# First up steps and the mixer's first step by row tiles, with reordered norms

## The chip, the core and the metric

The kernel runs on one NeuronCore of a Trainium2 chip. It has a matrix engine (TensorE, PE in the profile, with its weight loads apart as PEld), VectorE (DVE), ScalarE (ACT), GpSimd (POOL) and SyncE (SP). GpSimd and SyncE mainly start DMAs here. The metric is the device time of one execution in microseconds. Every engine works through its own queue in order and waits on semaphores for the others.

## The reference, cut to what matters

Two transformer-like blocks on 256 rows of 1024 features (and, in the first layer, 256 context rows). The parts around the change are layer 1's differential attention with its convolutional FFN, and the second block:

```python
# first block, last layer (l = 1)
h_x = h_x + gm * rms_norm(yx, norm_g[l, 1])                       # yx: projection of the attention
fx = conv_ffn(modulate(rms_norm(h_x, norm_g[l, 2]), shf, scf),    # norm at place A
              ffn_w_up[l], ffn_conv_w[l], ffn_conv_b[l], ffn_w_down[l])
h_x = h_x + gf * rms_norm(fx, norm_g[l, 3])
# second block
x = x + token_mixer(rms_norm_2(x, norm_mix_g[l]), w_in[l], ...)   # norm at place B
x = x + squared_relu_mlp(rms_norm_2(x, norm_mlp_g[l]), w_up[l], w_down[l])   # norm at place C
return rms_norm_2(x, final_norm_g)

def rms_norm(x, g):
    y = x * lax.rsqrt(jnp.mean(x * x, axis=-1, keepdims=True) + EPS)
    return y * g
def modulate(xn, shift, scale):
    return xn * (1 + scale) + shift
```

Everything is float32.

## The kernel before

**Products in three parts.** To get nearly float32 precision out of the matrix engine's fp32r matmuls, each operand is split in a high part (rounded to fp32r) and a low part (the rest). A product is high x high + high x low + low x high (`three`). A weight unit is 128 partitions x 1024 numbers; four units (`SLOTS`) are a step. For each unit SyncE loads `raw`, ScalarE copies it to the high part `wh` (L1741) and VectorE subtracts to get `wl` (L2655); both engines' `split(units=...)` do that. `unit_used` tells that TensorE is through with a slot, `lo_done` that a unit is split. SyncE loads a raw slot again when its unit is split.

**Activations.** The residual `res` has two row tiles of 128 rows. A norm goes: ScalarE squares a row tile with a sum and takes the root (`norm_first` for tile 0, `norm_second` for tile 1 in two halves); VectorE takes the reciprocal and multiplies the row (`norm_rows`, into `xn`); TensorE transposes eight blocks of 128 x 128 per row tile against the identity; then scale and shift are applied by feature, which are partitions now (ScalarE for even blocks, VectorE for odd ones, into `normed`), ScalarE copies to the high part `uh` and VectorE makes the low part. At places A and C the low part stands in the columns 256 to 511 of `uh`, so that one 512-column matmul with a high weight block covers high x high and high x low; a second one with the low weight block has 256 columns. `step_features` does such a step: 4 units x 2 halves x 4 output tiles, 32 pairs of matmuls (L669 to L672). At place B the row tiles are the stationary operand and 512 weight columns stream (`mix_first`, by row tile already), with `ul` for the low part.

**Order around place A** (after layer 1's attention). `project_heads` gives the projection in PSUM, tile 0 first, tile 1 in two halves of columns. `finish_rows` on ScalarE squares the projection, on VectorE multiplies by the gate (`gate_y`), adds to the residual (`add_gated`), normalises (`norm_rows`), and then `prep` on both engines applies scale and shift by pairs of blocks over both row tiles. The units of the first up step are split in between, one at a time. On TensorE `turn_normed(ahead, first, second)` transposes tile 0's first four blocks, tile 0's other four, and then tile 1; ahead and between stand `keep_clock`'s identity matmuls: 5, 8 and 3 of them. An identity matmul is float32 and shows as two passes (L785). Then follow eleven up steps (L670), five loop turns of two and one more, and then the down projection (`project`), whose first activations are split by `start_late`. **Place B** has 5 and 12 identity matmuls around the transposes of tile 0; its first three units are split into buffers of their own (`first_unit`), and the gain is multiplied behind the transposes (`apply_tile`). **Place C** is like A with a plain residual (`add_plain` reads PSUM) and 0, 5 and 3 identity matmuls; eight up steps follow, four loop turns of two.

**PSUM** has two halves of four banks used in turn; `open_group` waits until the half is marked empty (`emptied`), which VectorE does (`tick`).

What sets the order is each engine's program, written out by hand.

Of the kernel before, what the change touches and what calls it, by code (L numbers as in the profile page):

```python
# [15 lines left out]
P = 128  # L16
D = 1024
# [167 lines left out]
def build(nc, a, out):  # L185
    ctx = ExitStack()
    with ctx:
# [161 lines left out]
        def turned_tile(half, f, c0, c1):  # L349
            return ps[:, half + f % 4, c0:c1]  # L350
# [268 lines left out]
        def _(pe):  # L619
# [39 lines left out]
            def step_features(fresh=False):  # L659
# [3 lines left out]
                for j in units(fresh):  # L663
# [91 lines left out]
            def turn_normed(ahead, first, second):  # L755


                halves = [open_group()]
                turned_norms[0] += 1

                def turn(half, t, f):
                    return pe.transpose(turned_tile(halves[half], f, t * P, (t + 1) * P), xn[:, t, f * P:(f + 1) * P], ident[:, :])

                n = 3 * turned_norms[0] - 2
                keep_clock(ps[:, halves[0] + 3, 384:TOK], ahead)
                pe.wait_ge(xn_vec, n)
                for f in range(4):
                    turn(0, 0, f)
                keep_clock(ps[:, halves[0] + 3, 384:TOK], first)
                halves.append(open_group())  # L770
                for f in range(4, KD):
                    turn(1, 0, f)
                keep_clock(ps[:, halves[0] + 3, 384:TOK], second)
                for f in range(KD):
                    if f % 4 == 0:
                        pe.wait_ge(xn_vec, n + 1 + f // 4)
                    mm = turn(f // 4, 1, f)
                    if f % 2:
                        mm.then_inc(turned, 1)

# [647 lines left out]
            step_features()  # L1428
            project(2, 6, half=True, apart=True)
            turned_norms[0] += 1  # L1430
            tiles_half = open_group()

            def turn_tile(t):


                n = 3 * turned_norms[0] - 2
                for f in range(KD):
                    if f == 0 or t and f == 4:
                        pe.wait_ge(xn_vec, n + (1 + f // 4 if t else 0))
                    mm = pe.transpose(ps[:, tiles_half + 2 * t + f // 4, (f % 4) * P:(f % 4 + 1) * P], xn[:, t, f * P:(f + 1) * P], ident[:, :])  # L1440
                    if f % 4 == 3:
                        mm.then_inc(turned, 1)

            def mix_first():
# [5 lines left out]
                s, low = S.next(), SLOTS * (turned_norms[0] - 1)  # L1450
                for t in range(2):
                    for j in range(SLOTS):
                        if t == 0:
                            pe.wait_ge(lo_done, s * SLOTS + (j + 1))
                        if j % 2 == 0:
                            pe.wait_ge(u_low, low + 2 * t + j // 2 + 1)
# [214 lines left out]
            def tile_apart(half, lh8, ll8, kt):  # L1671


                for c in range(2):
                    for j in range(SLOTS):
                        mm = three(ps[:, half + 2 + c, :], lh8[:, kt + j, P:2 * P], ll8[:, kt + j, P:2 * P],
                                   wh[:, j, c * 512:(c + 1) * 512], wl[:, j, c * 512:(c + 1) * 512], False, j == SLOTS - 1)
                        if c:
                            mm.then_inc(unit_used, 1)
                        elif j == SLOTS - 1:  # L1680
                            mm.then_inc(half_done, 1)

# [30 lines left out]
            turn_normed(0, 5, 3)  # L1713
            with pe.Fori(0, 4) as i:
                S.enter(i, 2)
                G.enter(i, 2)
                step_features(fresh=True)
                step_features()
            S.leave(4)
            G.leave(4)  # L1720
# [4 lines left out]
        def _(act):  # L1725
# [134 lines left out]
            def prep():  # L1860
# [3 lines left out]
                for q in range(SLOTS):  # L1864
                    if q % 2 == 0:
                        hb = group_full()
                    else:
                        act.wait_ge(turned, Q.next() + 1)
                    f = 2 * q
                    T.mark(act.activation(normed[:, f, :], turned_tile(hb, f, 0, SEQ), ACT.Identity,  # L1870
                                          scale=acol[:, 0, f:f + 1], bias=shift(0, f)), act_own)
                    halves[0] += 1
                    T.settle()
                    act.wait_ge(u_half, halves[0])
                    T.mark(act.activation(pair_of(uh, q), pair_of(normed, q), ACT.Copy), u_high)
                    if q in (1, 2):
                        split(units=range(1 + q, 2 + q))
# [257 lines left out]
            def finish_rows():  # L2135
# [10 lines left out]
                wait_residual(0)  # L2146
                norm_first()
# [3 lines left out]
                split(units=range(0, 1))  # L2151
                for _ in norm_second():
                    pass
                split(units=range(1, 2))
# [205 lines left out]
            prep()  # L2360
# [20 lines left out]
            def split_first(units):  # L2381


                act.wait_ge(lo_done, (S_MIX - 1) * SLOTS + 1)
# [4 lines left out]
            def tile_highs(t):  # L2389

                cols = slice(t * P, (t + 1) * P)
                for b in range(2):
                    halves[0] += 1
                    act.wait_ge(u_half, halves[0])
# [1586 lines left out]
```

## Time and profile before

| | |
|---|---|
| median of 3 timed runs | 1782.68 us (1782.07 to 1782.8) |
| the profiled execution's own time | 1780.91 us |
| its span, first to last instruction | 1779.0 us |
| TensorE busy | 1746.6 us |
| VectorE busy | 1189.8 us |
| ScalarE busy | 855.7 us |
| granted TensorE clock, mean | 0.997 |

The span is what the trace covers; positions below are in microseconds from its start. A busy time is the sum of instructions as the profiler gives them. A matmul's duration holds its way through the array, so starts, not durations, tell the rate of a row of them. Place A lies at 1123 to 1151, B at 1319 to 1343, C at 1585 to 1608.

### The profile page before, as it was taken

How to read it: one execution, taken by the hardware profiler on the slowest of the kernel's cores; microseconds unless marked ns; L12 is line 12 of the kernel's file. 1: busy time of each engine (PE TensorE's matmuls, PEld its weight loads, DVE VectorE, ACT ScalarE, POOL GpSimd, SP SyncE). 2: the span in 40 equal slices, each digit the busy share in tenths (PEclk: the TensorE clock that was granted, in tenths of full speed). 3: DMA queues.
4: the chain of work that ended last, by engine and by line, in shares of the span. 5: the costliest groups of instructions: out<-in, count | busy, mean ns of one | idle time of the engine just before them, and what ended most of it. 6: DMA issues, size and time to landing. Idle time of an engine off the chain costs nothing.

```text
span 1779.0 us, 25139 instructions
## 1 busy us (share of the span) xinstructions
PE 1746.6 (98%) x9243; PEld 1458.5 (82%) x9243; DVE 1189.8 (67%) x1574; ACT 855.7 (48%) x1247; POOL 85.3 (5%) x160
## 2 busy tenths in 40 slices
PE   7999999999999999999999999899999999999998
PEld 6778788787688888888888888788889987878887
DVE  4867767676377688644357667677775696776665
ACT  5334333342456433333345556677664646654454
POOL 3010001101000110000000000000001000000000
PEclk9999999999999999999999999999999999999999
DMA  9645545545265476432323222455656554547663
GB/s 330 231 142 157 168 146 177 159 141 168 90 240 189 125 231 186 129 99 82 118 88 102 83 72 84 151 175 185 198 176 205 161 163 143 187 143 215 188 193 126
DMA packets 155406, 282.38 MB, mean 159 GB/s; under 512 B 12924, under 2 KB 86772, under 8 KB 155185
## 3 DMA queue, kind: packets, MB, share of 16 engines
q1 hardware_dynamic: 138672, 223.69, 39.9%
q0 software_dynamic: 16640, 57.42, 11.0%
q8 instruction: 62, 1.02, 0.2%
q14 instruction: 32, 0.25, 0.0%
HBM read 276.83 MB, written 4.23 MB: 158 GB/s over the span
## 4 chain that ended last, share of the span: by engine, by line
PE 85%; DVE 6%; ACT 3%; issue 3%; DMA 1%; SPq 1%; DVEq 0%; ACTq 0%
PE ps L632 24%; PE ps L634 24%; PE ps L633 24%; PE ps L670 3%; DVE wl L2655 2%; PE ps L669 1%; PE ps L957 1%; ACT wh L1741 1%; PE ps L964 1%; PE ps L1264 1%; SPq L539 1%; DMA raw<-in_ffn_w_up 1%; PE ps L1243 1%; DVE arena L3172 1%; PE ps L914 1%
## 5 line engine op out<-in xcount | busy, mean ns | idle before, releaser
L2655 DVE TENSOR_TENSOR wl<-raw,wh 128x1024 fp32r<-128x1024 f32 (+1 forms) x381 | 444.1, 1180 | 317.4 <-ACT wh L1741 315.9
L1741 ACT ACTIVATE wh<-raw 128x1024 fp32r<-128x1024 f32 (+2 forms) x377 | 383.3, 1026 | 547.3 <-PE ps L634 486.5
L632 PE MATMUL ps<-wh,uh 128*128 128x512 f32 (+1 forms) x772 | 289.6, 375 | 1.2 <-ACT arena L2452 1.1
L633 PE MATMUL ps<-wl,uh 128*128 128x512 f32 (+1 forms) x772 | 282.2, 366 | 0.0
L634 PE MATMUL ps<-wh,ul 128*128 128x512 f32 (+1 forms) x772 | 282.2, 366 | 0.0
L632 PE MATMUL ps<-uh,wh 128*128 128x512 f32 (+2 forms) x752 | 262.5, 349 | 0.7 <-ACT arena L1908 0.7
L633 PE MATMUL ps<-ul,wh 128*128 128x512 f32 (+2 forms) x752 | 259.6, 345 | 0.0
L634 PE MATMUL ps<-uh,wl 128*128 128x512 f32 (+2 forms) x752 | 259.6, 345 | 0.0
L632 PE MATMUL ps<-wh,ah 128*128 128x512 f32 x584 | 229.4, 393 | 1.2 <-DVE al L2935 1.2
L634 PE MATMUL ps<-wh,al 128*128 128x512 f32 x584 | 227.4, 389 | 0.0
L633 PE MATMUL ps<-wl,ah 128*128 128x512 f32 x584 | 227.3, 389 | 0.0
L670 PE MATMUL ps<-uh,wh 128*128 128x512 f32 x608 | 213.7, 398 | 4.4 <-DVE spare L2677 4.2
L2716 DVE SCALAR_TENSOR_TENSOR arena<-arena,cvec 128x1024 f32<-128x1024 f32 x140 | 173.7, 1282 | 8.2 <-DMA arena<-in_ada_w 1.0
L632 PEld LDWEIGHTS ps<-wh,uh 128*128 128x128 f32 x772 | 145.6, 189 | 32.4 <-issue 6.7
L633 PEld LDWEIGHTS ps<-wl,uh 128*128 128x128 f32 x772 | 145.7, 189 | 24.9 <-issue 2.4
L634 PEld LDWEIGHTS ps<-wh,ul 128*128 128x128 f32 x772 | 145.5, 188 | 23.9
L632 PEld LDWEIGHTS ps<-uh,wh 128*128 128x128 f32 (+1 forms) x752 | 142.0, 189 | 22.2 <-issue 3.5
L634 PEld LDWEIGHTS ps<-uh,wl 128*128 128x128 f32 (+1 forms) x752 | 142.0, 189 | 17.5
L633 PEld LDWEIGHTS ps<-ul,wh 128*128 128x128 f32 (+1 forms) x752 | 142.1, 189 | 16.7
L669 PE MATMUL ps<-uh,wl 128*128 128x256 f32 x532 | 148.6, 279 | 0.0
L670 PEld LDWEIGHTS ps<-uh,wh 128*128 128x128 f32 x608 | 113.9, 189 | 31.4 <-issue 4.7
L632 PEld LDWEIGHTS ps<-wh,ah 128*128 128x128 f32 x584 | 109.7, 188 | 25.7 <-issue 3.6
(387 smaller groups left out, 2079.0 us busy)
## 6 DMA issues: line engine op xcount, KB each, us to landing
raw<-in_ffn_w_up SPq DMA_DIRECT2D x176, 256.0 KB
arena<-in_ada_w POOLq DMA_DIRECT2D x80, 512.0 KB, 4.3
raw<-in_w_in SPq DMA_DIRECT2D x60, 512.0 KB
raw<-in_ret_w_in SPq DMA_DIRECT2D x48, 512.0 KB
raw<-in_ffn_w_down SPq DMA_DIRECT2D x40, 512.0 KB
raw<-in_ret_w_out SPq DMA_DIRECT2D x32, 512.0 KB
raw<-in_w_up SPq DMA_DIRECT2D x32, 512.0 KB
raw<-in_w_down SPq DMA_DIRECT2D x32, 512.0 KB
```

Source lines behind the costliest of these rows:

```text
L539: sp.dma_start(o.rearrange("p (k z n) -> p k z n", k=2, z=2)[:, :, z, :], v[:, :, c:c + 256]).then_inc(first_loaded[i % 8], 16)
L632: pe.matmul(o, lh, rh, start=first, stop=False)
L633: pe.matmul(o, lh, rl, start=False, stop=False)
L634: return pe.matmul(o, ll, rh, start=False, stop=last)
L669: pe.matmul(ps[:, hb + m, 0:SEQ], ll, uh[:, f, 0:SEQ], start=False, stop=False)
L670: mm = pe.matmul(ps[:, hb + m, :], lh, uh[:, f, :], start=f == 0, stop=f == KD - 1)
L914: mm = pe.matmul(ps[32 * x:32 * x + 32, half + 3, 0:256], select[:, c, :], sums[q][:, c, x * 256:(x + 1) * 256], start=c == 0, stop=c == 1)
L957: mm = pe.matmul(o, qkt[:, 2 + f, k * P:(k + 1) * P], qkt[:, f, 0:n], start=f == 0, stop=f == 1)
L964: mm = pe.matmul(ps[:, half + t % 2, :], v0[:, c:c + P], vres[:, k, :], start=n == 0, stop=n == len(reads[t]) - 1)
L1741: T.mark(act.activation(wh[:, j, 0:size], raw[:, j, 0:size], ACT.Copy), hi_done)
L2655: T.mark(vec.tensor_tensor(wl[:, j, 0:size], raw[:, j, 0:size], wh[:, j, 0:size], ALU.subtract), lo_done)
L2716: ins = vec.scalar_tensor_tensor(out=o, in0=w, scalar=c32[:, k, c:c + 1], in1=o, op0=ALU.mult, op1=ALU.add)
```

## The change

All of it lies at the three places and at the end of layer 1's up steps.

- The identity matmuls of `keep_clock` at the three places go.
- A and C: the first up step is a new `step_tiles`: per unit it works on one row tile at a time, each pair with 256 columns (high and low of that tile) for the high weight block and 128 for the low one. Order: units 0 to 2 on tile 0, the transposes of tile 1, units 0 to 2 on tile 1, unit 3 on tile 0, unit 3 on tile 1. The other steps are `step_features` as before. At C one loop turn of two steps becomes one step behind the loop.
- A and C: scale and shift by row tile: ScalarE applies blocks 0 to 3 (`tile_even`), VectorE blocks 4 to 7 (`tile_late`); high and low by pairs of blocks of one row tile (`pair_high`, `pair_low`). ScalarE does tile 1's squares (`norm_second`) between tile 0's pairs 1 and 2.
- A: units 0 and 1 are split ahead of `finish_rows`; the product of gates (`take_gates`) moves between two heads' scaled values; tile 1's second square of the projection goes ahead of the first norm.
- C: units 0 to 2 are split early, into `first_unit`'s buffers; tile 0 is transposed inside the projection's last pass.
- B: the gain is multiplied into the rows ahead of the transposes (`gained_rows`), with a new DMA of the gain's row into `gn`; ScalarE and VectorE then read the transposes from PSUM and make high and low (`tile_low`); unit 3 is done last for both tiles.
- End of the up steps: two units instead of three are split ahead of `start_late`.

```diff
-            turn_normed(5, 8, 3)
+            open_tiles()
+            turn_tile(0)
+            step_tiles(0)
             with pe.Fori(0, 5) as i:
                 S.enter(i, 2)
                 G.enter(i, 2)
-                step_features(fresh=True)
+                step_features()
                 step_features()
...
+            def step_tiles(low, early=0):
+                hb = open_group()
+                s = S.next()
+                for these, t in ((range(0, 3), 0), (range(0, 3), 1), (range(3, 4), 0), (range(3, 4), 1)):
+                    for j in these:
+                        if t == 0:
+                            pe.wait_ge(lo_done, s * SLOTS + (j + 1))
+                        pe.wait_ge(u_low, low + SLOTS * t + j + 1)
+                        unit_h, unit_l = first_unit(j) if j < early else (wh[:, j, :], wl[:, j, :])
+                        for k in range(2):
+                            f = 2 * j + k
+                            both, high = tile_of(uh[:, f, :], t), uh[:, f, t * P:(t + 1) * P]
+                            for m in range(4):
+                                o = slice(k * 512 + m * P, k * 512 + (m + 1) * P)
+                                sums = ps[:, hb + m, t * P:(t + 1) * P]
+                                if f:
+                                    pe.matmul(sums, unit_l[:, o], high, start=False, stop=False)
+                                mm = pe.matmul(tile_of(ps[:, hb + m, :], t), unit_h[:, o], both, start=f == 0 and t == 0, stop=f == KD - 1 and t == 1)
+                                if f == 0:
+                                    mm = pe.matmul(sums, unit_l[:, o], high, start=False, stop=False)
+                        if t:
+                            mm.then_inc(unit_used, 1)
+                        elif j == 2:
+                            turn_tile(1)
...
-            keep_clock(ps[:, tiles_half + 3, 384:TOK], 5)
             turn_tile(0)
-            keep_clock(ps[:, tiles_half + 3, 384:TOK], 12)
             mix_first()
...
+                        if (c, j) == (1, 1):
+                            open_tiles()
+                            turn_tile(0)
...
-            turn_normed(0, 5, 3)
-            with pe.Fori(0, 4) as i:
+            step_tiles(3 * SLOTS, early=3)
+            with pe.Fori(0, 3) as i:
...
             def finish_rows(gain0, scale0):
 
+                row_scales(gain0, scale0)
                 half = 4 * (par.next() % 2)
                 gate_y(half, 0, whole[0], vec_own)
                 add_gated(0, whole)
                 gate_y(half + 2, 1, parted[0], vec_own)
-                norm_rows(0, whole)
                 gate_y(half + 3, 1, parted[1], emptied)
-                add_gated(1, parted)
-                row_scales(gain0, scale0)
-                split(units=range(0, 1))
+                norm_rows(0, parted)
+                tiles_half = begin_tiles()
+                added = add_parts(1)
+                next(added)
+                tile_late(0, tiles_half, scale0 - 8)
+                pair_low(0, 0)
+                next(added)
+                pair_low(0, 1)
+                split(units=range(2, 3))
                 norm_rows(1, parted)
+                pair_low(0, 2)
+                pair_low(0, 3)
+                tile_late(1, tiles_half, scale0 - 8)
+                for q in range(SLOTS):
+                    pair_low(1, q)
+                tick(emptied)
+                split(units=range(3, 4))
...
-            split(units=range(0, 3))
+            split(units=range(0, 2))
             start_late(lambda j: hid2[:, j, :], SEQ)
-            split(units=range(3, 4))
+            split(units=range(2, 4))
...
+            split_first(range(0, 2))
+            row_scales(MLPG0, None)
             vec.wait_ge(rows_done, 4)
             add_plain(0, 0, 2)
+            split_first(range(2, 3))
+            norm_rows(0, parted)
             vec.wait_ge(half_done, 3)
             add_plain(1, 0, 1)
-            norm_rows(0, whole)
-            row_scales(MLPG0, None)
+            tiles_half = begin_tiles()
+            tile_late(0, tiles_half, None)
+            pair_low(0, 0)
             vec.wait_ge(unit_used, S.now() * SLOTS)
             add_plain(1, 1, 1)
             tick(emptied)
...
+            pool.wait_ge(lo_done, (S_MIX - 1) * SLOTS + 1)
+            pool.dma_start(gn, a["norm_mix_g_2"].to_broadcast([P, D])).then_inc(gain_loaded, 16)
```

## Rows read from the trace of the kernel before

**Rows 1.** Part 1 of the page: busy us (share of the span) xinstructions.
```profile
PE 1746.6 (98%) x9243; PEld 1458.5 (82%) x9243; DVE 1189.8 (67%) x1574; ACT 855.7 (48%) x1247; POOL 85.3 (5%) x160
```
**Rows 2.** Part 4 of the page: shares of the chain that ended last.
```profile
PE 85%; DVE 6%; ACT 3%; issue 3%; DMA 1%; SPq 1%; DVEq 0%; ACTq 0%
```
**Rows 3.** Timeline of TensorE at A: start, us, engine, line, operation, count, [idle before].
```profile
1126.31 1.28 PE L785 MATMUL ps<-ident 128*128 128x128 f32 x10
...
1130.30 0.66 PE L762 MATMUL ps<-ident,arena 128*128 128x128 f32 x4 [2.71 <-DVE arena L2798]
...
1138.56 0.77 PE L670 MATMUL ps<-uh,wh 128*128 128x512 f32 x1 [2.20 <-DVE spare L2677]
...
1151.04 0.63 PE L670 MATMUL ps<-uh,wh 128*128 128x512 f32 x2
...
1162.33 0.63 PE L670 MATMUL ps<-uh,wh 128*128 128x512 f32 x2
```
**Rows 4.** Windows at A: stretch, length, busy (x) of PE to POOL, clock, DMA.
```profile
1131.65:1135.07 3.42, 3.42 (x18) 3.42 (x18) 2.94 (x7) 2.73 (x7) 0.00 (x0) 0.50 0.02 5
...
1138.48:1141.89 3.41, 3.33 (x10) 2.89 (x11) 3.00 (x5) 2.28 (x4) 0.00 (x0) 0.50 0.10 16
```
**Rows 5.** Timeline of ScalarE at A.
```profile
1123.79 1.02 ACT L2140 ACTIVATE junk<-ps 128x1024 bf16<-128x1024 f32 x1 [2.33 <-PE ps L634]
...
1127.78 1.06 ACT L1817 ACTIVATE junk<-res 128x1024 bf16<-128x1024 f32 x1 [1.44 <-DVE res L3141]
...
1132.13 0.63 ACT L1828 ACTIVATE junk<-res 128x512 bf16<-128x512 f32 x1 [0.75 <-DVE res L3141]
...
1134.08 0.30 ACT L1837 ACTIVATE st<-st 128x1 f32<-128x1 f32 x1
```
**Rows 6.** Timeline of VectorE and TensorE at B, and TensorE's next step.
```profile
1325.97 0.75 DVE L2798 TENSOR_SCALAR arena<-res,st 128x1024 f32<-128x1024 f32 x1
...
1327.55 1.29 DVE L3466 TENSOR_TENSOR arena<-ps,acol 128x512 f32<-128x512 f32 x2
...
1330.31 0.48 PE L632 MATMUL ps<-first_h,uh 128*128 128x512 f32 x1
...
1343.09 0.28 PE L632 MATMUL ps<-uh,wh 128*128 128x256 f32 x1
```
**Rows 7.** Timeline of TensorE at C, and its next step.
```profile
1590.44 0.60 PE L762 MATMUL ps<-ident,arena 128*128 128x128 f32 x4
...
1596.39 0.47 PE L670 MATMUL ps<-uh,wh 128*128 128x512 f32 x1 [2.05 <-DVE spare L2677]
...
1607.52 0.63 PE L670 MATMUL ps<-uh,wh 128*128 128x512 f32 x2
```
**Rows 8.** Timeline of TensorE where layer 1's down projection begins.
```profile
1265.28 0.47 PE L632 MATMUL ps<-wh,ah 128*128 128x512 f32 x1 [1.18 <-DVE al L2935]
1265.59 0.40 PE L633 MATMUL ps<-wl,ah 128*128 128x512 f32 x1
1265.82 0.39 PE L634 MATMUL ps<-wh,al 128*128 128x512 f32 x1
```
**Rows 9.** Timeline of matmuls (PE) and weight loads (PEld) around four 8-column passes.
```profile
119.98 0.51 PE L923 MATMUL ps<-pick,adas 128*128 128x8 f32 x4
120.34 0.48 PE L632 MATMUL ps<-ah,pfh 128*128 128x512 f32 x1
...
120.31 0.19 PEld L632 LDWEIGHTS ps<-ah,pfh 128*128 128x128 f32 x1
120.42 0.19 PEld L633 LDWEIGHTS ps<-al,pfh 128*128 128x128 f32 x1
```
**Rows 10.** Timeline rows of VectorE and ScalarE with tiles of 128 and 256 columns.
```profile
1115.51 0.73 DVE L3374 TENSOR_SCALAR arena<-ps,st 128x128 f32<-128x128 f32 x2
...
1307.34 0.40 ACT L1743 ACTIVATE ah<-arena 128x256 fp32r x1
1308.61 0.42 DVE L2658 TENSOR_TENSOR al<-arena,ah 128x256 fp32r<-128x256 f32 x1
```

More of the change, by code:

```diff
@@ L753, in _, with open_tiles @@
             turned_norms = [0]
-            def turn_normed(ahead, first, second):
-                halves = [open_group()]
+            def open_tiles():
                 turned_norms[0] += 1
[L761 to L773, printed above, removed]
+                tiles_half[0] = open_group()
@@ L1858, in _, with tile_even, pair_high, tile_pairs @@
             rms_parts = [0]
-            def prep():
+            def tile_even(t, q):
+                act.wait_ge(turned, turned0[0] + 2 * t + 1)
+                for f in (2 * q, 2 * q + 1):
+                    T.mark(act.activation(normed[:, f, t * P:(t + 1) * P], tile_bank(tiles_half, t, f), ACT.Identity,
+                                          scale=acol[:, 0, f:f + 1], bias=shift(0, f)), act_own)
+            def pair_high(t, q):
+                if q > 1:
+                    halves[0] += 1
+                    act.wait_ge(u_half, halves[0])
+                T.settle()
+                cols = slice(t * P, (t + 1) * P)
+                T.mark(act.activation(uh[:, 2 * q:2 * q + 2, cols], normed[:, 2 * q:2 * q + 2, cols], ACT.Copy), u_high)
+            def tile_pairs(t, between=lambda: None):
+                for q in range(2):
+                    tile_even(t, q)
+                    pair_high(t, q)
+                between()
+                for q in range(2, 4):
+                    pair_high(t, q)
+            turned0 = [0]
+            def begin_tiles():
                 norms[0] += 1
                 act.wait_ge(acol_ready, norms[0])
[L1864 to L1877, printed above, removed]
+                turned0[0] = Q.base
+                Q.base += 4
+                return 4 * (par.next() % 2)
             def start_late(src, n, done, signal=emptied):
@@ L2150, in finish_rows @@
                 root_halves(act_evac)
-                split(units=range(0, 1))
-                for _ in norm_second():
-                    pass
-                split(units=range(1, 2))
+                wait_residual(0)
+                norm_first()
             def wait_residual(part):
@@ L2359, in _, with second_rows @@
             shift0[0] = 24
-            prep()
+            tiles_half = begin_tiles()
+            split(units=range(2, 3))
+            def second_rows():
+                for _ in norm_second():
+                    pass
+            tile_pairs(0, second_rows)
+            tile_pairs(1, lambda: split(units=range(3, 4)))
             first = par.now()
@@ L2379, in _, with split_first @@
             shift0[0] = None
[L2381 to L2384 removed]
+            def split_first(step, units):
+                act.wait_ge(lo_done, (step - 1) * SLOTS + 1)
                 for j in units:
@@ L2392, in tile_highs @@
                 for b in range(2):
-                    halves[0] += 1
-                    act.wait_ge(u_half, halves[0])
-                    T.mark(act.activation(uh[:, 4 * b:4 * b + 4, cols], normed[:, 4 * b:4 * b + 4, cols], ACT.Copy), u_high)
-            split_first(range(0, 2))
+                    act.wait_ge(turned, Q.next() + 1)
+                    T.mark(act.activation(uh[:, 4 * b:4 * b + 4, cols], ps[:, tiles_half + 2 * t + b, :].rearrange("p (f n) -> p f n", f=4), ACT.Copy), u_high)
+            split_first(S_MIX, range(0, 2))
             hb = 4 * (par.next() % 2)
@@ L2412, in _ @@
             root_halves(act_evac)
-            par.next()
-            Q.base += 4
-            norms[0] += 1
+            tiles_half = 4 * (par.next() % 2)
             tile_highs(0)
-            split(units=range(3, 4))
             for _ in norm_second():
                 pass
+            split(units=range(3, 4))
             tile_highs(1)
@@ L3798, in _ @@
             tick(emptied)
-            split(units=range(0, 1))
+            pair_low(0, 1)
+            pair_low(0, 2)
+            pair_low(0, 3)
             norm_rows(1, parted)
-            prep(None)
+            tile_late(1, tiles_half, None)
+            for q in range(SLOTS):
+                pair_low(1, q)
+            tick(emptied)
+            split(units=range(3, 4))
             def read_hidden(k):
```

171 lines of the change are left out of this document (85 added, 86 removed).

## The prediction

> **What bounds the kernel now.** I read first the busy shares: the TensorE row is busy for 98% of the span, VectorE for 67%, ScalarE for 48% [rows 1]. Then the chain that ended last: 85% of it is matmul time and 6% VectorE [rows 2]. So nearly everywhere the end moves one for one with TensorE's queue, and the change can only act where that queue stands still or where it gets longer. Third, the timeline of TensorE around the three norms, and fourth the same stretch of VectorE and ScalarE. I call the places A (first up step of the layer-1 FFN), B (mixer's first step) and C (first up step of the MLP). The reader is to see: at A the last projection matmul is followed by 10 identity passes at 1126.31, a first transpose at 1130.30 and the first real matmul only at 1138.56 [rows 3]; at B the first step runs from 1330.31 to 1343.09 [rows 6]; at C the transposes begin at 1590.44 and the step runs from 1596.39 to 1607.52 [rows 7].
>
> The profiled execution took 1780.91 us around a span of 1779.0; the median of the timed runs is 1782.68. I work the sum as differences on the trace and put them on 1782.68.
>
> **The price of a matmul, which decides A and C.** An ordinary up step is 32 pairs of one 512-column and one 256-column matmul: 1151.04 to 1162.33, so 11.29 us or 0.353 a pair [rows 3]. Matmuls of 512 columns follow each other every 0.23 us [rows 8], which leaves 0.12 for one of 256. The new step does each pair twice, once per row tile: 64 matmuls of 256 columns and 64 of 128. The columns are the same, the weight loads double, from 64 to 128. Does a 128-column matmul cost its columns (half of the 0.107 that 256 columns take, so about 0.06) or its weight load? Four passes with only 8 columns, each with a fresh 128-column load, stand from 119.98 until the next matmul starts at 120.34, and the two loads behind them, of the fp32r kind that the step uses, start at 120.31 and 120.42: 0.11 apart [rows 9]. The columns can't be the limit there, so I take 0.112 for 128 columns and 0.120 for 256. A unit on one row tile (8 of each) is then 1.86 us, the whole step 8 x 1.86 = 14.85 us against 11.3 at most before: 3.6 us more work. The lower end is 0.06: 1.44 a unit and tile, 11.5 a step, nearly nothing more.
>
> The Trainium skill, page "TensorE: Matmul & The Clock Gate", section "LDWEIGHTS (loading the stationary operand)", puts a load at its columns over 1.2 GHz, 107 ns for 128, whatever the rows: by that rule the trace agrees. Its section "Weight-path perf modes" has loads of 128 columns of a type other than FP32 go about twice as fast, and "Back-to-back issue gap" gives 81 ns a matmul at 128 columns; by that an A or C step would be some 2 us shorter than mine.
>
> **A.** *Ahead of the tiles.* Splits of units 0 and 1 now stand before the row work. ScalarE is idle for 2.33 us ahead of its square of the projection at 1123.79 [rows 5] and a split takes 1.04, so two just fit if their weights are there; SyncE may load these slots as soon as the last projection step is split, some 8 us before. VectorE's two are 1.2 each and end where its first gated product begins: +0.15. The moved product of the gates (1.2) fits in VectorE's pause behind the first head's scaled values at 1115.51 [rows 10]. If that cover were thin the cost is what sticks out, up to 0.5. *Tile 0.* Its root ends at 1129.25 as now (the square at 1127.78 [rows 5], 1.16 with its read, and 0.29). The normalisation comes in two halves of about 0.45 (0.75 for a whole one [rows 6]) behind one more gated half: tile 0 is turned by 1131.1 and no longer in two parts with eight dummies between. Now what is queued: ScalarE does two 128-column activations (about 0.64) and a high copy (0.40) per pair; VectorE has one residual half (0.7), four late tiles (0.73 for two, so 1.4), and then the first low (0.42) [rows 10]: it ends at 1133.3. TensorE starts there, 5.3 us before 1138.56. Units 0 and 1 last to 1137.0; unit 2 waits, since its high pair stands behind tile 1's two squares on ScalarE (2.25 from 1132.13 to 1134.38 [rows 5], here 1132.95 to 1135.2) and its low behind VectorE's split and normalisation: 1137.25. It ends at 1139.1. *Tile 1.* It is turned only now, in order, to 1140.0, and nothing of it can be applied before: transpose latency, four late tiles and a low are 2.85 us after unit 2's end, so TensorE stands for 2.0 and goes on at 1142.0. Five units of 1.86 remain: the step ends at 1151.3, against 1151.04.
> *Clock.* The trace shows 0.50 granted at 1131.65 to 1135.07 and again at 1138.48 to 1141.89 [rows 4]. The second spell lies on the first step (12.48 us instead of 11.3). So the dummies did not hold the clock here. After the change TensorE does 0.9 us of work in the 7 us from 1126.3 to 1133.3, so I expect a spell again, with half of the work it covers lost. It begins earlier, over a partly idle stretch; by the same edges as before it covers 1133.3 to 1135.07: 0.9 lost, of which unit 2's wait hides 0.25. A: 1152.0, +1.0. Bounds: -2.3 with cheap loads; +2.8 with a spell wholly on the work.
>
> **C.** The units go to buffers of their own, so units 0 to 2 are split while the projection runs; the row work loses 0.2. TensorE turns tile 0 inside the last projection pass, which then ends at 1591.35 instead of 1590.44, and everything of tile 1 is 0.9 later. The first product cannot start before the projection's bank is marked empty: the last residual half waits for 1591.5, and behind it in VectorE's queue, after four late tiles and one low, come 0.6 and the mark: 1592.7. That is 3.7 earlier than 1596.39 [rows 7]. Three units on tile 0 to 1598.25, turned tile 1 to 1599.15, then the same 2.85: start at 1601.1, five units, end at 1610.4 against 1607.52: +2.9. With cheap loads 1607.1, -0.4. Upper end +3.5.
>
> **B.** This step was by tiles already, so no load is added: 24 x 2 matmuls of 512 columns in either. The gain moves into the normalisation: two products of about 0.65 each (two of that size take 1.29) replace one of 0.75 from 1325.97 [rows 6]; but the pair of multiplications of 1.29 behind the transposes goes, and ScalarE reads PSUM itself. First half turned 1327.15, high copy to 1327.95, low to 1328.6: TensorE starts at 1328.65 instead of 1330.31, behind the last identity passes [rows 6]. Tile 0's three units (4.1) end at 1332.75. Tile 1's normalisation, with squares starting at 1329.55, ends at 1332.7 and 1333.4, the low at 1334.7. TensorE stands for 1.1 in three pieces, then does three units (4.1) and unit 3 twice (2.7): 1341.6 against 1343.09 [rows 6], -1.5. The pause is shorter than at A and most of it was filled before; if the clock falls now, half of a spell, 1.7, is lost: +0.2.
>
> **End of the FFN.** Splitting two units instead of three ahead of the late activations lets VectorE reach the first low activation one split (1.2) earlier. TensorE waited 1.18 for exactly that [rows 8], so about 0.1 remains: -1.1. Bounds -1.2 and 0. The two units moved behind are wanted 5 us later, which covers them.
>
> **Nothing for the rest.** Scale rows earlier (0.17 in a pause); the gain's DMA, on GpSimd's queue some 15 us ahead of its reader and in front of waits that fall later; one loop turn less and one step unrolled. Each +-0.2. Later steps have their weights: TensorE ran the steps behind A and C without a gap, so an earlier or later start passes on one for one.
>
> **Sum.** A +1.0, B -1.5, C +2.9, end -1.1: +1.3, so 1784.0 us, the same within what can be told (0.2% is 3.6 us).
>
> **Rivals.**
> 1. *Weight loads hide under the columns.* For it: equal columns, and the queue may pull loads ahead; against: the two loads 0.11 apart [rows 9]. A -2.3, B -1.5, C -0.4, end -1.1: -5.3, 1777.4, faster. At 0.081 a matmul (the figure of the page above) A and C would each be about 1.6 better than in my sum, some 1781. Chance 0.15 for the two together, of which half is over 0.2%.
> 2. *The clock falls at all three places*, as only identity passes held it at B and C. The place: the stretch from the last projection matmul to tile 1. It decides once TensorE's work there is as thin as it was ahead of 1131.65. Price: A +2.6, B +0.2, C +2.9 and 1.7, end -1.1: +6.3, 1789.0, slower. For it: A fell even with identity passes. Against: the pauses at B (1.5 and 0.85) and C (1.35 and 1.95) are each below the 2.05 idle at C before [rows 7], through which the clock stayed. Chance 0.2.
> 3. *B's gain is given back* in the mixer, where TensorE waits for VectorE's softmax, and nothing is won at the end of the FFN since ScalarE's copies are late: +1.0 -0.2 +2.9 -0.1 = +3.6, 1786.3. Chance 0.12.
> My own sum has 0.53.
>
> **Range and chances.** From rival 1's near half to rival 2: 1778.8 to 1788.5. Faster by over 0.2%: half of rival 1 and a little of mine, 0.13. Slower: most of rival 2, half of rival 3, a tenth of mine, 0.27. Same 0.60.
>
> **What would show it.** The first up steps have 128 weight loads; inside a unit on one tile the starts are 0.12 and 0.11 apart at full clock (else, if 0.06, rival 1). TensorE stands about 2 us behind the second set of transposes at A and C, ended by VectorE's low pair, and hardly at B. The granted clock is 0.5 once near A and 1.0 at B and C. The wait ahead of the down projection is below 0.4. C's step ends later after the projection than the 17.1 us (1590.44 to 1607.52) it takes now. I am wrong if A and C come out shorter than now, or if a split ahead of the row work holds up ScalarE's first square.

## The result and the profile after

The changed kernel takes 1788.77 us (median of 6 runs, 1786.61 to 1793.8), the kernel before, run beside it, 1782.38 (6 runs, 1780.6 to 1783.09): ratio 1.0044, 95% interval 1.0034 to 1.0054. The medians lie 6.4 us apart; the ratio on record isn't their quotient and stands for 7.8 us, its interval for 6.1 to 9.6. Forecast were 1.3 us more and a range of 1778.8 to 1788.5. The profiled execution took 1788.12 us with a span of 1786.2, 7.2 us above the span before. Part 1 and part 4 of the page after answer to [rows 1, 2]:

```profile
PE 1749.3 (98%) x9289; PEld 1462.3 (82%) x9289; DVE 1191.2 (67%) x1586; ACT 859.2 (48%) x1263; POOL 86.1 (5%) x161
...
PE 92%; DVE 4%; ACT 2%; issue 1%; DMA 1%; SPq 0%; DVEq 0%; ACTq 0%
```

The busy share doesn't move. The 7.2 us can be placed by measuring each place from the start of the last matmul of the projection ahead of the transposes to the start of the ordinary step behind the first one. I call this the length of the place. (At C the changed kernel transposes inside the projection's last pass, six matmuls before its end; both kernels are measured from the same matmul there.)

| place | before | after | difference | forecast |
|---|---|---|---|---|
| A | 25.18 | 30.10 | +4.92 | +1.0 |
| B | 18.11 | 17.66 | -0.45 | -1.5 |
| C | 18.91 | 22.83 | +3.92 | +2.9 |
| wait ahead of the down projection | 1.56 | 0.42 | -1.14 | -1.1 |

These make +7.25. What is left nearly cancels: -0.5 in the ten up steps of layer 1 behind A, +0.26 ahead of A, +0.2 in the rest. (Lengths before: from 1126.09, 1324.98 and 1588.85; the wait is the last up matmul's start at 1263.72 to 1265.28.) The rows at 1151.04 and 1607.52 of [rows 3, 7] each hold two matmuls, the last of the first step and the first of the next: after both comes the low product at L672, with which a new step goes on. So the next steps begin one matmul later, at 1151.27 and 1607.76:

```profile
1151.50 0.28 PE L672 MATMUL ps<-uh,wl 128*128 128x256 f32 x1
1607.99 0.28 PE L672 MATMUL ps<-uh,wl 128*128 128x256 f32 x1
```

**A.** TensorE's timeline after, answering to [rows 3]: start, us, operation, [idle before and its releaser].

```profile
1126.35 0.39 PE L634 MATMUL ps<-wh,al 128*128 128x512 f32 x1
1130.44 1.94 PE L769 MATMUL ps<-ident,arena 128*128 128x128 f32 x8 [3.71 <-DVE arena L2832]
1134.39 0.55 PE L796 MATMUL ps<-uh,wh 128*128 128x256 f32 x1 [2.01 <-DVE uh L2868]
...
1142.58 1.04 PE L769 MATMUL ps<-ident,arena 128*128 128x128 f32 x8
1145.53 0.39 PE L796 MATMUL ps<-uh,wh 128*128 128x256 f32 x1 [1.92 <-DVE uh L2868]
...
1156.45 0.39 PE L670 MATMUL ps<-uh,wh 128*128 128x512 f32 x1
```

The step starts 0.83 us later than forecast (1134.39 here, 1133.56 in the forecast once it is moved by the 0.26 us by which this projection ends later), and three units on tile 0 take 8.19 us instead of 5.6. Both come from the same stretch: the eight transposes take 1.94 us here and 1.09 in a run below at full clock. The windows of the same stretch, answering to [rows 4] (busy of PE, PEld, DVE, ACT, POOL, then the granted clock, DMA share and GB/s), say why:

```profile
1126.30:1129.73 3.43, 0.43 (x2) 0.01 (x1) 3.08 (x6) 2.87 (x8) 0.00 (x0) 1.00 0.71 237
1129.73:1139.97 10.24, 7.52 (x34) 7.18 (x35) 7.66 (x18) 6.00 (x15) 0.00 (x0) 0.50 0.17 53
1139.97:1146.80 6.83, 4.91 (x42) 4.67 (x43) 2.21 (x6) 3.43 (x8) 0.00 (x0) 1.00 0.00 0
1146.80:1150.21 3.41, 3.41 (x18) 3.41 (x18) 2.30 (x5) 3.03 (x4) 1.05 (x2) 0.50 0.08 25
```

Before there were two stretches of 3.4 us at half clock (1.2 instead of 2.4 GHz), the first of them mostly over identity passes [rows 4]. Now there is one of 10.24 us, which began while TensorE stood idle, and one of 3.41. The pitch of the same pair of matmuls shows the clock: 0.42 us from 1139.33 to 1139.75, 0.22 from 1140.33 to 1140.55.

```profile
1139.33 0.52 PE L796 MATMUL ps<-uh,wh 128*128 128x256 f32 x1
...
1139.75 0.45 PE L796 MATMUL ps<-uh,wh 128*128 128x256 f32 x1
...
1140.33 0.33 PE L796 MATMUL ps<-uh,wh 128*128 128x256 f32 x1
1140.49 0.22 PE L795 MATMUL ps<-uh,wl 128*128 128x128 f32 x1
1140.55 0.34 PE L796 MATMUL ps<-uh,wh 128*128 128x256 f32 x1
```

**B**, TensorE after, answering to [rows 6]:

```profile
1328.58 0.39 PE L634 MATMUL ps<-wh,al 128*128 128x512 f32 x1
1330.46 1.23 PE L769 MATMUL ps<-ident,arena 128*128 128x128 f32 x8 [1.50 <-DVE arena L3515]
1332.88 0.47 PE L632 MATMUL ps<-first_h,uh 128*128 128x512 f32 x1 [1.19 <-DVE ul L3523]
...
1339.18 0.50 PE L632 MATMUL ps<-first_h,uh 128*128 128x512 f32 x1 [0.75 <-DVE ul L3523]
...
1346.24 0.28 PE L632 MATMUL ps<-uh,wh 128*128 128x256 f32 x1
```

**C**, TensorE after, answering to [rows 7]; the projection's last matmul ahead of the transposes starts at 1591.97, 3.12 later than before:

```profile
1593.48 1.06 PE L769 MATMUL ps<-ident,arena 128*128 128x128 f32 x8 [1.12 <-DVE arena L2832]
...
1597.13 0.39 PE L796 MATMUL ps<-uh,first_h 128*128 128x256 f32 x1 [1.20 <-DVE spare L2711]
...
1602.76 1.04 PE L769 MATMUL ps<-ident,arena 128*128 128x128 f32 x8
1605.48 0.39 PE L796 MATMUL ps<-uh,first_h 128*128 128x256 f32 x1 [1.68 <-DVE uh L2868]
...
1614.80 0.39 PE L670 MATMUL ps<-uh,wh 128*128 128x512 f32 x1
```

The first idle, 1.12 us inside the projection's last pass, was in no step of the forecast. What it waits for, the rows of tile 0, is late. First ScalarE, then VectorE, in the same stretch:

```profile
1587.33 1.06 ACT L2423 ACTIVATE first_h<-raw 128x1024 fp32r<-128x1024 f32 x1 [1.03 <-DMA raw<-in_w_up]
...
1591.14 1.06 ACT L1831 ACTIVATE junk<-res 128x1024 bf16<-128x1024 f32 x1 [0.28 <-DVE res L3839]
```

```profile
1588.42 1.23 DVE L3505 TENSOR_TENSOR first_l<-raw,first_h 128x1024 fp32r<-128x1024 f32 x1 [0.87 <-ACT first_h L2423]
...
1589.84 1.22 DVE L3839 TENSOR_TENSOR res<-res,ps 128x1024 f32<-128x1024 f32 x1
```

The second early split waits for its weights until 1587.33, VectorE's low part for that split until 1588.42, and the residual's addition of tile 0 stands behind it in the queue: 1589.84. Before, it started at 1585.20, which with the 3.12 us is 1588.32: 1.5 us late. The square behind it is late by the same (1591.14 against 1586.50 + 3.12).

### The profile page after: what moved, and what is told of

Its sections match the earlier page's. It is cut to its first block, busy times and chain, and to the rows that moved or that the text cites. A ratio compares the mean times of both kernels' runs of the same rounds, so it can differ in the third digit from the quotient of the medians.

```text
span 1786.2 us, 25218 instructions
## 1 busy us (share of the span) xinstructions
PE 1749.3 (98%) x9289; PEld 1462.3 (82%) x9289; DVE 1191.2 (67%) x1586; ACT 859.2 (48%) x1263; POOL 86.1 (5%) x161
## 3 DMA queue, kind: packets, MB, share of 16 engines
q8 instruction: 63, 1.03, 0.2%
## 4 chain that ended last, share of the span: by engine, by line
PE 92%; DVE 4%; ACT 2%; issue 1%; DMA 1%; SPq 0%; DVEq 0%; ACTq 0%
PE ps L632 24%; PE ps L634 24%; PE ps L633 24%; PE ps L670 7%; PE ps L669 3%; PE ps L796 1%; PE ps L980 1%; PE ps L987 1%; PE ps L1287 1%; DVE wl L2689 1%; PE ps L821 1%; PE ps L1266 1%; PE ps L937 1%; DMA arena<-in_ada_w 0%; PE ps L672 0%
## 5 line engine op out<-in xcount | busy, mean ns | idle before, releaser
L670 PE MATMUL ps<-uh,wh 128*128 128x512 f32 x544 | 189.8, 396 | 0.0
L669 PE MATMUL ps<-uh,wl 128*128 128x256 f32 x476 | 132.9, 279 | 0.0
L633 PEld LDWEIGHTS ps<-wl,ah 128*128 128x128 f32 x584 | 109.7, 188 | 22.8 <-issue 0.5
```

Source lines behind the costliest of these rows:

```text
L633: pe.matmul(o, lh, rl, start=False, stop=False)
L669: pe.matmul(ps[:, hb + m, 0:SEQ], ll, uh[:, f, 0:SEQ], start=False, stop=False)
L670: mm = pe.matmul(ps[:, hb + m, :], lh, uh[:, f, :], start=f == 0, stop=f == KD - 1)
```

## Experiments

All ratios are to the kernel before, run beside each: its median is 1780.88 us for `a_old`, `c_old`, `ac_old` and `a_fill`, and 1781.03 for the others. The absolute times in the expectations start from 1782.4, so what is compared is the difference to the kernel before. Theory: three things make it slower, the doubled weight loads (3.5 us at A and at C), the half clock at A, and TensorE's waits for tile 1 and, at C, for the early splits.

### One part at a time

`a_old` has place A as before and all the rest changed, `c_old` place C as before, `ac_old` both as before, so that B and the end of the FFN are all that is changed.

In short, not line for line:

```diff
 a_old
-            open_tiles(); turn_tile(0); step_tiles(0)
+            turn_normed(5, 8, 3)          # and five loop turns, one more step
 c_old
-            step_tiles(3 * SLOTS, early=3)   # with open_tiles, turn_tile(0) in the pass
+            turn_normed(0, 5, 3)          # and four loop turns
 ac_old: both
```

> The changed kernel with place A (layer 1's first up step) put back as it was before: identity matmuls, transposes in three sets, the ordinary first step, norms and splits in the old order. B, C and the end of the up steps stay changed. Theory (the loss is made at two places, A by about 5 us and C by about 4 us, while B gives 0.5 and the end of the up steps 1.1): this run loses C's 4.2 and gains 1.6, so 2.6 us over the kernel before, about 1785.0. Rival 1 (only the fallen clock at A makes the loss): 1781 or less, since A is as before. Rival 2 (A costs nothing in most executions, the profiled one was unlucky): as the changed kernel, 1788.

> The changed kernel with place C (the MLP's first up step) put back as it was before. Theory: A's 5 us stay, B and the end give 1.6, one loop effect 0.7: about 1785.3. Rival 1 (the clock at A makes all of the loss): as the changed kernel, 1788. Rival 2 (A costs nothing in most executions): 1781.

> A and C both as before; only B (mixer's first step) and the order at the end of layer 1's up steps stay changed. Theory: -0.5 at B and -1.1 at the end, so 1.6 us under the kernel before, about 1780.9: TensorE starts the down projection 1.2 us earlier and nothing gives it back. Rival (the mixer's softmax chain gives B's gain back, the end is an effect of A's change): within 0.5 us of the kernel before.

Measured: `a_old` 1784.80, ratio 1.0023 (1.0014 to 1.0032); `c_old` 1783.88, 1.0020 (1.0012 to 1.0029); `ac_old` 1779.47, 0.9996 (0.9987 to 1.0005). A and C each cost 4 to 5 us (`c_old` and `a_old` against `ac_old`: 0.24 and 0.27%), and the effects add up: 0.23 + 0.20 + 0.04 is 0.47%, against 0.44 for the whole. The first two runs lie 3.9 and 3.0 us over the kernel before by the medians, where their theory had 2.6 and 2.9. That A costs nothing is out, since `c_old` (1.0012 or more) lies clear of `ac_old` (1.0005 or less); that A makes all of the loss is out, since `a_old` (1.0014 or more) lies clear of it too. B and the end together gave 0.7 us by the ratio and 1.4 by the medians, where 1.6 were expected of the run and 2.6 in the prediction; the interval holds 0, so no gain is proven. Half-clock stretches at A, B and C in the three profiles, in this order:

```profile
1140.07:1143.48 3.41, 3.41 (x12) 2.94 (x11) 3.00 (x5) 2.28 (x5) 0.00 (x0) 0.50 0.42 135
1327.80:1331.20 3.40, 2.81 (x7) 2.29 (x8) 2.62 (x5) 2.06 (x6) 0.00 (x0) 0.50 0.11 41
```
```profile
1130.51:1140.75 10.24, 7.59 (x34) 7.25 (x35) 7.62 (x17) 5.92 (x15) 0.00 (x0) 0.50 0.17 53
1147.57:1150.99 3.42, 3.42 (x18) 3.42 (x18) 2.34 (x5) 3.00 (x4) 1.05 (x2) 0.50 0.12 43
1601.55:1604.96 3.41, 3.41 (x13) 2.93 (x13) 2.94 (x5) 2.33 (x4) 0.00 (x0) 0.50 0.47 139
```
```profile
1130.51:1133.92 3.41, 3.41 (x19) 3.41 (x18) 2.83 (x6) 2.44 (x8) 0.00 (x0) 0.50 0.02 5
1594.72:1598.13 3.41, 3.41 (x14) 2.92 (x13) 2.82 (x5) 2.65 (x5) 0.37 (x1) 0.50 0.48 156
```

`c_old`, whose A is the changed one, repeats the changed kernel's A: 10.24 us at half clock, 6.8 at full, 3.4 at half, and a length of 30.14 against 30.10. In the profiles with A as before (the kernel before, `a_old`, `ac_old` and `tiles_last` below) no stretch at A is longer than 3.41 us. Such a short stretch is a draw of the single execution: `a_old` has one at B, where neither the kernel before nor the changed one shows any, and `c_old` and `ac_old` have one at C, whose code is that of before. It can make 1.0 to 1.6 us of a difference at a place (C as before is 20.4 and 20.3 us long with it in `c_old` and `ac_old` and 18.9 without in the kernel before, B as changed 18.6 in `a_old` and 17.7 in the changed kernel; 1.6 is `c_square` against `a_fill` at A, 26.98 against 25.38), or nothing where it lies on identity passes: with one there, A as before is 23.6 us long in `ac_old`, while the 25.18 of the kernel before hold one on real work.

The granted clock, averaged over an execution, is on record for every timed run and not only for the profiled ones:

| kernels | runs | mean granted clock of a run |
|---|---|---|
| before | 63 | 0.996 to 0.998 |
| `a_old`, `ac_old` (A as before) | 22 | 0.996 to 0.998 |
| changed | 6 | 0.993 to 0.997 |
| `c_old` (A changed) | 11 | 0.993 to 0.996 |

`c_old` and `ac_old` differ at A alone, and the median of their runs is 0.995 against 0.997. So the longer fall at A is no freak of the two profiled executions. 0.001 less over some 1786 us is 3.6 us more at half clock, which costs 1.8 us if all of it lies on work. The changed kernel's fastest run (1786.61) has 0.997 and its slowest (1793.8) 0.993: four such steps, and 7.2 us apart.

### The clock at A

`a_fill` is the changed kernel with identity matmuls again in A's two pauses:

```diff
             open_tiles()
+            keep_clock(ps[:, tiles_half[0] + 3, 384:TOK], 16)
             turn_tile(0)
+            keep_clock(ps[:, tiles_half[0] + 3, 384:TOK], 10)
             step_tiles(0)
```

> The changed kernel with identity matmuls put back into A's two pauses: 16 ahead of tile 0's transposes (3.5 us of the 3.9 us pause), 10 behind them (2.2 us of the 2.3 us pause). Theory (the granted clock fell to 0.5 since TensorE stood still there, and 13.6 us of half clock cost A some 4 us): no row at 0.5 between 1126 and 1157, the 48 matmuls of units 0 to 2 on tile 0 at 0.116 instead of 0.171 us, the step ends 4 to 5 us earlier, about 1784. Rival (the doubled weight loads and the wait for tile 1 make A's loss, the clock only shows it): the clock holds but less than 1.5 us comes back, 1787.

Measured: 1784.03, ratio 1.0025 (1.0014 to 1.0037). The profile (1782.1 us, span 1780.1, the fastest of 7 runs) has the granted clock at 1.0 all through A, B and C. TensorE at A:

```profile
1125.05 0.39 PE L634 MATMUL ps<-wh,al 128*128 128x512 f32 x1
1125.28 3.73 PE L808 MATMUL ps<-ident 128*128 128x128 f32 x32
1129.01 1.09 PE L769 MATMUL ps<-ident,arena 128*128 128x128 f32 x8
1129.94 2.40 PE L808 MATMUL ps<-ident 128*128 128x128 f32 x20
1132.29 0.35 PE L796 MATMUL ps<-uh,wh 128*128 128x256 f32 x1
...
1141.08 0.39 PE L796 MATMUL ps<-uh,wh 128*128 128x256 f32 x1 [1.92 <-DVE uh L2870]
...
1150.43 0.40 PE L670 MATMUL ps<-uh,wh 128*128 128x512 f32 x1
```

A is 25.38 us long here instead of 30.10: the clock costs 4.7 us at A in the profiles, and 1.0044 against 1.0025, some 3.4, in the times. The expected 4 to 5 us are there in the trace; the times alone, with intervals that touch, would not rule out the rival's 1.5. The run is 3.2 us over the kernel before by the medians, 4.5 by the ratio, where 1.6 were expected: the 1784 was met because its starting point was 1.5 us too high. Nor is the clock held in every execution: the other runs have 0.995 to 0.999, and the one with 0.995 took 1790.44 us. The work itself runs as the forecast had it at full clock: first unit 7.24 us behind the last projection matmul (forecast 7.2), tile 1's 16.03 (15.9), end 25.38 (25.2).

### The weight loads alone

`tiles_last` is the kernel before, with only its eleventh up step of layer 1 done by row tiles. Its rows and weights are ready there, and the trace has no idle of TensorE inside the step.

```diff
-            step_features()
+            step_by_tiles()   # in short: units 0 to 3 on tile 0, then units 0 to 3 on tile 1
```

> The kernel before, with one change: the eleventh up step of layer 1, an ordinary step that waits for nothing new, does its units on row tile 0 and then on row tile 1, as the new first step does (128 matmuls and weight loads of 256 and 128 columns instead of 64 of 512 and 256; the same columns). Theory (a matmul can't follow another faster than a 128-column weight load, 0.112 us): the step takes 14.8 us instead of 11.3, the time is 3.5 us longer. Rival (loads hide, the columns decide): 0.3 us longer.

Measured: 1784.47, ratio 1.0019 (1.001 to 1.0029), 3.4 us. TensorE: the step's first starts and its last:

```profile
1251.11 0.27 PE L1442 MATMUL ps<-uh,wh 128*128 128x256 f32 x1
1251.22 0.22 PE L1445 MATMUL ps<-uh,wl 128*128 128x128 f32 x1
1251.28 0.33 PE L1442 MATMUL ps<-uh,wh 128*128 128x256 f32 x1
...
1265.73 0.33 PE L1442 MATMUL ps<-uh,wh 128*128 128x256 f32 x1
```

127 steps lie between 1251.11 and 1265.73: 0.115 each on average, 0.230 a pair, and 14.7 us for the step against 11.3. The starts inside a pair stand mostly 0.17 and 0.06 apart (0.16 and 0.06 from 1140.33 in the trace after), not 0.12 and 0.11 as forecast. By the letter of the prediction's sign, 0.06 would speak for rival 1; but starts don't tell how a pair's time is shared, and the pair does tell the two theories apart, since cheap loads gave 0.18 and two loads 0.23. The Trainium skill has 81 ns for a matmul of 128 columns (page "TensorE: Matmul & The Clock Gate", section "Back-to-back issue gap"); that would make an estimated 0.20 a pair with the 0.120 of the other, and the measurement of this fp32r kind decides: 0.23. Rival 1 is out. What isn't told apart: every matmul of this kernel has a load of its own, so the run prices a matmul with its load, and a fixed cost of each matmul whatever its load would give the same 0.115.

### The waits: tile 1 turned earlier, and C's splits behind the square

Both start from `a_fill`. `turn_early` puts tile 1's transposes behind unit 1 instead of unit 2, at A and C. `c_square` makes C's second and third early split wait until tile 0's addition and square are done, on both engines.

```diff
 turn_early
-                        elif j == 2:
+                        elif j == 1:
                             turn_tile(1)
 c_square
-            split_first(range(0, 2))
+            split_first(range(0, 1))
             ...
             add_plain(0, 0, 2)
-            split_first(range(2, 3))
             norm_rows(0, parted)
             ...
+            split_first(range(1, 3))
```

(Of `c_square` the diff shows VectorE's program; ScalarE's two calls change alike.)

> The changed kernel with identity matmuls in A's two pauses (as in the run before of that kind, some 3.1 us over the kernel before), and with tile 1's transposes one unit earlier in the new first steps, behind unit 1 on tile 0 instead of unit 2, at A and C. Theory (TensorE stands 2.0 us at each place since nothing is left to do between the transposes of tile 1 and its first low part; 2.85 us of latency): unit 2 on tile 0 fills it, 1.7 to 1.9 us gained at each place, about 0.5 us under the kernel before. Rival (tile 1's rows aren't ready a unit earlier, TensorE only waits ahead of the transposes instead): no gain, 3.1 us over.

> The changed kernel with identity matmuls in A's two pauses, and at C only unit 0 split ahead of the row work: ScalarE splits units 1 and 2 behind tile 0's square, VectorE behind the mark that empties the bank. Theory (the early splits wait for their weights' DMAs, hold ScalarE's square and VectorE's residual 1.5 us, and with them tile 0's transposes and the end): the square starts right behind VectorE's residual, tile 0's transposes follow the projection's matmuls without a gap, and the step ends 1.0 to 1.4 us sooner: 1.8 us over the kernel before. Rival (the end at C is set by VectorE's queue, whatever the order of the splits): no change, 3.1 us over.

`turn_early`: 1778.73, ratio 0.9990 (0.998 to 0.9999): 1.8 to 2.3 us faster than the kernel before, with the step by tiles still at both places; 0.5 were expected. It is some 6 us below `a_fill` by the two ratios, which are uncertain by 1 to 2 us each, where the two places give 4.0 in the profiles (A 23.33 long, C 21.04 against 22.97 in `a_fill`). The rest fits the clock, but no run isolates it: the mean granted clock is 0.998 to 1.0 in its 10 runs and 0.995 to 1.0 in the 7 of `a_fill`. Tile 1's turn no longer has an idle behind it; unit 2 on tile 0 fills the latency. TensorE at A in `turn_early`:

```profile
1137.48 0.34 PE L796 MATMUL ps<-uh,wh 128*128 128x256 f32 x1
1137.65 1.04 PE L769 MATMUL ps<-ident,arena 128*128 128x128 f32 x8
1138.44 0.31 PE L795 MATMUL ps<-uh,wl 128*128 128x128 f32 x1
```

`c_square`: 1783.86, ratio 1.0021 (1.0011 to 1.0032). The times can't tell it from `a_fill`; its runs reach from 1782.17 to 1789.76, and the two over 1789 have a granted clock of 0.994. The traces can. ScalarE at C in `c_square` has its square ahead of the two splits, and TensorE's transposes follow the projection at once:

```profile
1586.64 1.06 ACT L1833 ACTIVATE junk<-res 128x1024 bf16<-128x1024 f32 x1 [1.93 <-DVE res L3841]
...
1588.03 1.99 ACT L2425 ACTIVATE first_h<-raw 128x1024 fp32r<-128x1024 f32 x2
```
```profile
1588.99 0.39 PE L634 MATMUL ps<-wh,ul 128*128 128x512 f32 x1
1589.22 1.03 PE L769 MATMUL ps<-ident,arena 128*128 128x128 f32 x8
...
1610.50 0.39 PE L670 MATMUL ps<-uh,wh 128*128 128x512 f32 x1
```

C is 21.51 long instead of 22.97: the two early splits ahead of the row work cost 1.5 us, shown in one trace of each and not in the medians. The run moves the splits with their waits, so it doesn't part the two; in the trace after, the second split's wait for its DMA is 1.03 us of it. (A table load of 1.28 us on ScalarE stands between the second and the third split in the trace after, at 1588.41, and ahead of the square's turn in `c_square`, at 1583.22. It didn't hold the square in the trace after, which waited for VectorE's addition.)

### What the findings make together

`best` leaves C as before. At A it has the step by tiles with tile 1 turned behind unit 1, unit 3 whole for both tiles (16 loads fewer), and the identity matmuls; B is as changed, with identity matmuls of 7 and 5 around tile 0's transposes; the end of the FFN is as changed.

```diff
-                for these, t in ((range(0, 3), 0), (range(0, 3), 1), (range(3, 4), 0), (range(3, 4), 1)):
+                for these, t in ((range(0, 3), 0), (range(0, 3), 1)):
...
+                for f in (6, 7):          # unit 3: 512 and 256 columns, both row tiles
+                    for m in range(4): ...
```

> A candidate made of what the runs showed so far: C as before; at A the new step with identity matmuls in the two pauses, tile 1's transposes behind unit 1, and unit 3 done for both tiles at once (16 matmuls and loads less, 0.9 us); B changed, with identity matmuls (7 and 5) in its pauses; the end of the up steps changed. Expected against the kernel before: A -1.0 to -2.3, B -0.5, end -1.1, so 3 us faster, ratio 0.998. If the clock falls elsewhere or the gain at A is only from the absence of a spell that the kernel before has in few executions: 1.5 us.

Measured: 1777.55, ratio 0.9981 (0.9972 to 0.9990): 3.5 us faster than before and 10 to 11 faster than the change as it was. A is 22.5 us long (before 25.18, or 23.6 in `ac_old`), B 17.64 (18.11). The time is near the 3 us forecast; the 1.5 of its doubt lies just outside the interval, which is 1.8 to 5.0 us. In the profiles A's gain is 2.7 us against the kernel before, and 1.1 against `ac_old`, whose half-clock stretch lies on identity passes. The granted clock is 0.998 or 0.999 in all 11 runs. C has a half-clock stretch in the profiled execution, 1591.31 to 1594.72, behind the pause after tile 1's transposes. No identity matmuls stand in that pause, and none were tried there.

## Why the prediction was wrong

**The price of a matmul: right.** 0.112 and 0.120 were taken, 0.232 a pair, and 0.230 measured; 3.6 us more a step, 3.4 measured.

**A, order of the work: right.** At full clock the steps "starts there", "restart 1142.0" and "ends at 1151.3" stand within 0.2 us of `a_fill`. The wait of 2.0 behind tile 1's transposes is there (1.92 idle).

**A, clock: the term that failed.** The step was "it begins earlier, over a partly idle stretch; by the same edges as before it covers 1133.3 to 1135.07: 0.9 lost". It took the length and the number of the stretches at half clock from the trace before, and came to 0.65 net. The runs show 4.7 lost: the stretch began at 1129.73 and lasted 10.24 us, and a second one came at 1146.80; `c_old` repeats both, and with the two pauses filled neither is there in `a_fill`. Why the first lasts three times as long as any before stays open: no run varies that alone. Even the bound "+2.8 with a spell wholly on the work" has no working that reaches it: half of 3.41 us on top of 1151.3 is +2.0. That dummies "did not hold the clock here" was the wrong reading of [rows 3, 4]: with 5, 8 and 3 of them it fell, with 16 and 10 filling both pauses it did not in the profiles of `a_fill`, `turn_early` and `best`, and fell once, for 3.41 us from 1143.08, in that of `c_square`. Over the timed runs the granted clock is 0.995 to 1.0 in `a_fill`, 0.994 to 0.999 in `c_square`, and 0.998 to 1.0 in `turn_early` and `best`, where the idle of 1.92 us behind tile 1's transposes at A is gone too. So the fills make the fall rarer or shorter and don't rule it out.

**The baseline at A and C: 0.23 misread at each.** "Against 1151.04" and "against 1607.52" take the last matmul of the first step for the start of the next (1151.27 and 1607.76). With these, its own steps give A +0.7 and C +2.6, 0.8 in all instead of +1.3, further from what was measured.

**C: mechanism right, 1.3 short.** From the start of the first unit (1597.13 against 1595.8 in the forecast's frame) to the end (1614.80 against 1613.5) everything is late by the same 1.3 us. The step that failed is "units 0 to 2 are split while the projection runs; the row work loses 0.2" (`c_square`). It priced the splits by their work and not by the arrival of their weights, though the last section of the prediction named a split ahead of the row work as what would make it wrong. It lost 1.5, of which the second split's wait for its DMA is 1.03.

**B: a third of the size.** First product 4.30 us behind the projection's last matmul, 3.67 forecast: VectorE's two products take 1.42 and not 1.3, and the gate's product queued ahead of the low part starts only after 0.46 idle. Tile 1's first product comes 10.60 behind it instead of 9.8, and the 30 matmuls from there take 7.06 us instead of 6.8: +1.0 in all, so -0.45 for -1.5.

**End of the FFN: right** (-1.14 for -1.1).

**The rivals.** Rival 2 gave 1789.0, close to the 1788.77 measured, for the wrong reason: it let the clock fall at all three places, with A at +2.6; in the trace after it fell at A alone and cost 4.7 there. Its 1789.0 lay above the upper end of 1788.5, for which the prediction gives no reason. With the measured terms the sum is +4.92 - 0.45 + 3.92 - 1.14 = +7.25 on the trace, against 7.2 between the spans; the medians say +6.4, the ratio +7.8.

Left open: how often each place falls to half clock, since the timed runs have only a mean over the whole execution, and what makes the stretch at A 10.24 us long.

## What to carry to other kernels

Starting a step on the first row tile hides the latency of the second one, but where the weights are stationary it doubles the loads, and a matmul of 128 or 256 columns then costs some 0.115 us with its load: do by tiles only the units that cover the wait, and put the second tile's transposes one unit before the data is wanted. Identity matmuls in a pause are to be priced by what follows without them: the 26 that fill A's two pauses, 6.1 us of passes that delay nothing, save 4.7 us of clock in the profile and some 3.4 in the times. To judge such a place, read the granted clock of all runs beside the one that is profiled. A split moved ahead of row work is free only if its DMA has landed, since each engine's queue holds everything behind it.

## What the runs showed of the hardware

The clock granted to TensorE stayed at half for 10.24 us in the trace after, though real matmuls ran back to back from 1134.39 on; it was full again only at 1139.97. `c_old` shows the same 10.24 us from 1130.51. A stretch at half clock can lie wholly on work, as the 3.41 us from 1146.80, which came behind an idle of 1.92 us that ended at 1145.53. A pair of one 256-column and one 128-column matmul, each with a load of its own, has a pitch of 0.230 us at full clock and some 0.43 at half (1134.85, 1135.27, 1135.70 in the trace after).
